# A hybrid attention layer on 8 cores: the shift of the forgetting attention's scores folded into their second pass

## The chip, the cores and the metric

One Trainium2 chip; the program runs on all 8 cores of it. The metric is the device time of the slowest core, in microseconds (us). Each core computes two blocks of 128 query frames of one layer (block c of either half of the sequence) and reads all keys and values that they see. The cores exchange nothing.

## The reference

```python
# x: (1, 2048, 1024) float32, everything in float32
h = rmsnorm(x, pre_attn_g);  proj = h @ w_in
qa, ka, va, qb, kb, vb, f_logit = split(proj)
out_a = swa_sink_mixer(...)             # 8 heads, sliding window
log_f = log_sigmoid(f_logit + fox_forget_b);  F = cumsum(log_f)
# forgetting attention ("fox"), 8 heads of 64:
s = q_t . k_s / sqrt(64) + F[t] - F[s],  s <= t
out_b = softmax(s) @ vb
x = x + rmsnorm(concat(out_a, out_b) @ w_out, post_attn_g)
h = rmsnorm(x, pre_ffn_g)
x = x + rmsnorm(conv_ffn(h), post_ffn_g)
```

## The kernel before

Every product of float32 is made of parts that TensorE multiplies fast: a high part (fp32r) and the low rest. The program is one list per engine, written by hand, with semaphores between them; a wait holds everything behind it on its engine or queue.

The attention stage goes in steps up to about 298 us: projections of the key and value blocks, and between them the sliding-window heads and rough scores whose maxima give each query of the forgetting attention its shift. Each key block is stored to a scratch in device memory (`k_parts`, by head 64 rows of high parts and 64 of low parts; `store_k`, L512 to L518) and loaded again by head.

From about 298 to 397 us the forgetting attention runs, 8 heads of `PER_HEAD` = 6 groups g. A group is two units u, each with one PSUM bank of scores from a ring of five (`SCORE_BANKS`): in groups 0 to 3 of a head ("wide") a unit is one tile of 128 keys by all 260 queries, in groups 4 and 5 ("late") it is two tiles of keys by the 130 queries of the second block. TensorE's loop over g is `fox_score(g)`, then `weigh(g - 2)` (probabilities by values), and once a head `fox_tops(h + 1)`, the transposes of the next head's maxima. `fox_score` makes the scores with a key tile of 128 rows (64 high, 64 low) against `q_hh` (the high queries twice) and `q_ll` (the low queries twice), and takes off the shift with a third matmul: a matrix of -1 (`minus`) times a diagonal of shifts (`fox_shift`), L1572 in wide units, L1566 in late ones.

ScalarE takes the exponential (L961). The probabilities' high part is a copy, by VectorE for even groups (L1281) and ScalarE for odd ones (L934); VectorE makes the low part (L1288). VectorE also reduces the tops to a column (L1209, L1210), makes the diagonal of shifts (L1221, L1222), divides the outputs, and makes the low parts of the first output weights (L1310), each behind ScalarE's high part (`SPLIT_W`, groups 18, 24, 30, 36, and one at the end).

SyncE issues nearly all DMAs. Keys of head h (`load_keys`, L547 to L549) wait until head h - 2 is scored, values (L559 to L561) until it is weighed. Head 1's keys are issued behind the landing of the stores of the last block's first half of heads; then come the stores of the second half, and a wait for all of them (L643), ahead of the loads of head 2. Behind the attention stage stands a barrier of all engines, then the output projection's rest and the gated MLP.

## Time and profile before

| what | value |
|---|---|
| median of 3 runs | 639.68 us (637.36 to 641.49) |
| the profiled execution: its own time / span of its slowest core (core 4) | 635.71 / 634.1 us |
| spans of cores 0 to 7 | 627.5, 629.0, 630.1, 630.3, 634.1, 632.6, 626.9, 628.3 us |
| median span of cores 0 to 3, and 4 to 7 | 629.6, 630.4 us |
| forgetting attention, first score to last weighing (core 4) | 298 to 397 us |

A page tells of one execution on its slowest core; all times are from that span's start. An engine's busy share says how full it is, not whether it sets the end. Matmuls overlap, so their pace is read from the starts of neighbours, not from durations. In the rows below PE is TensorE, PEld its weight loads, DVE VectorE, ACT ScalarE, SPq the DMA queue of SyncE; square brackets at a row's end give the idle time before it and what ended it.

### The profile page before, as it was taken

How to read it: one execution, taken by the hardware profiler on the slowest of the kernel's cores; microseconds unless marked ns; L12 is line 12 of the kernel's file. 1: busy time of each engine (PE TensorE's matmuls, PEld its weight loads, DVE VectorE, ACT ScalarE, POOL GpSimd, SP SyncE). 2: the span in 40 equal slices, each digit the busy share in tenths (PEclk: the TensorE clock that was granted, in tenths of full speed). 3: DMA queues.
4: the chain of work that ended last, by engine and by line, in shares of the span. 5: the costliest groups of instructions: out<-in, count | busy, mean ns of one | idle time of the engine just before them, and what ended most of it. 6: DMA issues, size and time to landing. Idle time of an engine off the chain costs nothing. (4 is left out here: it accounts for less than half of the span.)

```text
span 634.1 us, 14859 instructions; the slowest of 8 cores (626.9 to 634.1 us)
## 1 busy us (share of the span) xinstructions
PE 591.5 (93%) x4684; PEld 570.5 (90%) x4684; DVE 441.6 (70%) x870; ACT 301.0 (47%) x569; POOL 51.6 (8%) x113
## 2 busy tenths in 40 slices
PE   2999998999999999998999999959999999999991
PEld 1689998999999999997999999959999999999991
DVE  2794424556747668767789997575998777787755
ACT  4644323143332333211667766554776555566533
POOL 1015021121102211001000000000000000000000
PEclk9999997999999999999999999998999999999997
DMA  8948956429464543279697784390576555555302
GB/s 227 284 114 239 230 156 194 144 73 281 136 174 134 155 134 89 69 156 238 171 312 206 246 226 141 77 295 3 168 220 211 200 196 180 172 177 180 132 1 67
DMA packets 61299, 107.85 MB, mean 170 GB/s; under 512 B 5512, under 2 KB 43304, under 8 KB 59688
## 3 DMA queue, kind: packets, MB, share of 16 engines
q1 hardware_dynamic: 57960, 104.25, 56.0%
q10 hardware_dynamic: 3264, 2.65, 1.7%
q8 instruction: 41, 0.67, 0.4%
q14 instruction: 34, 0.28, 0.2%
HBM read 86.54 MB, written 20.35 MB: 169 GB/s over the span
## 5 line engine op out<-in xcount | busy, mean ns | idle before, releaser
L1400 PE MATMUL all_banks<-all_parts,front_x_room 128*128 128x256 f32 (+1 forms) x768 | 108.8, 292 | 1.5 <-DVE all_first_parts L1117 1.5
L1400 PEld LDWEIGHTS all_banks<-all_parts,front_x_room 128*128 128x128 f32 x768 | 99.0, 192 | 2.2 <-issue 1.6
L147 PE MATMUL all_banks<-all_room,all_parts 128*128 128x260 f32 x320 | 91.2, 285 | 0.0
L146 PE MATMUL all_banks<-mlp_h_hi,all_parts 128*128 128x260 f32 x272 | 77.9, 286 | 6.0 <-DVE all_room L1883 5.9
L1772 ACT ACTIVATE all_parts<-all_raw 128x1024 fp32r<-128x1024 f32 x57 | 60.2, 1060 | 37.0 <-PE all_banks L148 35.1
L148 PE MATMUL all_banks<-mlp_h_hi,all_parts 128*128 128x260 f32 x272 | 77.7, 285 | 0.0
L1852 DVE TENSOR_TENSOR all_parts<-all_raw,all_parts 128x1024 fp32r<-128x1024 f32 x57 | 69.2, 1217 | 8.4 <-ACT all_parts L1772 8.4
L146 PE MATMUL all_banks<-front_x_room,all_parts 128*128 128x256 f32 (+1 forms) x224 | 70.0, 313 | 0.0
L147 PE MATMUL all_banks<-front_x_room,all_parts 128*128 128x256 f32 (+1 forms) x224 | 66.6, 297 | 0.0
L148 PE MATMUL all_banks<-front_x_room,all_parts 128*128 128x256 f32 (+1 forms) x224 | 66.5, 297 | 0.0
L1198 DVE SCALAR_TENSOR_TENSOR attention_fox_top<-all_banks,front_negF,attention_fox_top 128x130 f32<-128x130 f32 (+1 forms) x116 | 46.5, 409 | 28.8 <-PE all_banks L1510 23.7
L961 ACT ACTIVATE front_own_x<-all_banks,attention_negF 128x130 f32<-128x130 f32 (+1 forms) x128 | 49.3, 422 | 35.6 <-PE all_banks L1572 21.6
L147 PEld LDWEIGHTS all_banks<-all_room,all_parts 128*128 128x128 f32 x320 | 61.2, 191 | 0.0
L146 PEld LDWEIGHTS all_banks<-mlp_h_hi,all_parts 128*128 128x128 f32 x272 | 52.1, 192 | 6.6 <-issue 6.6
L148 PEld LDWEIGHTS all_banks<-mlp_h_hi,all_parts 128*128 128x128 f32 x272 | 52.2, 192 | 0.0
L146 PE MATMUL all_banks<-mlp_m_hi,all_parts 128*128 128x256 f32 x168 | 46.6, 277 | 0.0
L147 PE MATMUL all_banks<-mlp_m_lo,all_parts 128*128 128x256 f32 x168 | 46.5, 277 | 0.0
L148 PE MATMUL all_banks<-mlp_m_hi,all_parts 128*128 128x256 f32 x168 | 46.5, 277 | 0.0
L146 PEld LDWEIGHTS all_banks<-front_x_room,all_parts 128*128 128x128 f32 x224 | 42.2, 189 | 2.2 <-issue 0.6
L147 PEld LDWEIGHTS all_banks<-front_x_room,all_parts 128*128 128x128 f32 x224 | 42.3, 189 | 1.4
L148 PEld LDWEIGHTS all_banks<-front_x_room,all_parts 128*128 128x128 f32 x224 | 42.2, 188 | 1.5
L1288 DVE TENSOR_TENSOR front_x_room<-front_own_x,front_x_room 128x520 fp32r<-128x520 f32 x48 | 33.3, 693 | 10.2 <-ACT front_x_room L934 5.1
(245 smaller groups left out, 1510.7 us busy)
## 6 DMA issues: line engine op xcount, KB each, us to landing
all_raw<-w_a SPq DMA_DIRECT2D x22, 512.0 KB, 5.0
all_raw<-w_g SPq DMA_DIRECT2D x22, 512.0 KB, 4.9
all_raw<-w_down SPq DMA_DIRECT2D x22, 512.0 KB, 4.2
v_parts<-all_first_parts SPq DMA_DIRECT2D x16, 512.0 KB, 3.8
all_parts<-v_parts SPq DMA_DIRECT2D x16, 512.0 KB, 7.7
all_parts<-k_parts SPq DMA_DIRECT2D x15, 512.0 KB, 6.4
all_raw<-w_own SPq DMA_DIRECT2D x14, 512.0 KB, 10.6
front_own_x<-xT SPq DMA_DIRECT2D x6, 1024.0 KB, 6.4
```

Source lines behind the costliest of these rows:

```text
L146: nc.tensor.matmul(out, w_hi, x_hi, start=start, stop=False)
L147: nc.tensor.matmul(out, w_hi, x_lo, start=False, stop=False)
L148: return nc.tensor.matmul(out, w_lo, x_hi, start=False, stop=stop)
L961: i = nc.scalar.activation(fox_prob[:, g % RING, place_of(u, offset, cols)], score_bank(u)[:, offset:offset + cols.stop - cols.start], ACT ...
L1198: nc.vector.scalar_tensor_tensor(top, rough_scores, negF8[:, t, h:h + 1], top, ALU.add, ALU.max).then_inc(side_read, 1)
L1288: nc.vector.tensor_tensor(by_part(g)[:, 1], fox_prob[:, g % RING], by_part(g)[:, 0].bitcast(F32), ALU.subtract).then_inc(fox_lo_done, 1)
L1400: i = nc.tensor.matmul(value_banks(n)[:, e, 0:cols.stop - cols.start], x[:, p % 2, k, t * P:(t + 1) * P], w[:, k, cols], start=first, stop ...
L1772: nc.scalar.activation(w_hi[n % PARTS], raw[:, n % RAWS], ACT.Copy).then_inc(w_hi_done, 1)
L1852: nc.vector.tensor_tensor(w_lo[n % PARTS], raw[:, n % RAWS], w_hi[n % PARTS].bitcast(F32), ALU.subtract).then_inc(w_lo_done, 1)
```

## The change

The second pass of the scores no longer takes the key tile of 128 rows. It takes 65 rows: the 64 high parts of the keys and a row of -1, against the 64 rows of low queries and a row that holds the shifts. So the shift needs no matmul of its own, and the product of low keys and low queries falls away. The high key rows for this lie in four places of their own (`k_rows`) and are loaded a second time from `k_parts`, 2 x 256 KB for each head; for head 0 GpSimd copies one half of them, ScalarE and DMAs bring the other. GpSimd writes the rows of -1.

The row of shifts is made by four transposes of the column of maxima on TensorE, which take one turn of the ring of score banks in each head (`row_bank`, turn 6 of 13), and one VectorE operation on one partition; for head 0 it is made ahead of the loop. The diagonal goes. In group 0 the first pass of both units comes ahead of the second passes. Of a head's groups VectorE now makes the high parts of 0 and 2, ScalarE those of 1, 3, 4 and 5. Only one half of the low queries is loaded. Output weight 3 is split in group 44 and at the end instead of group 36. `load_head(1)` is issued three steps later.

```diff
+    HIGH_BY_DVE = [g for g in range(NG) if g % PER_HEAD in (0, 2)]
+    HIGH_BY_ACT = [g for g in range(NG) if g % PER_HEAD not in (0, 2)]
-    SPLIT_W = {18: 0, 24: 1, 30: 2, 36: 3}
+    SPLIT_W = {18: 0, 24: 1, 30: 2, 44: 3}
+    RING_TURNS, ROW_TURN = 2 * PER_HEAD + 1, 6
...
+        k_rows = [[k_hi[:, 0].rearrange("p j n -> p (j n)"), k_hi[:, 2].rearrange("p j n -> p (j n)")],
+                  [R1[:, 6 * UNIT:7 * UNIT], R1[:, 7 * UNIT:8 * UNIT]]]
...
@@ SyncE
-                        for half in range(2):
+                        for half in range(2 if part == 2 else 1):
...
+                def load_rows_of_keys(h, e):
+
+                    first = BLK if h == 0 and e == 0 else 0
+                    sp.dma_start(k_rows[h % 2][e][0:HD, first:].bitcast(F32),
+                                 dram["k_parts"][h][0:HD, e * S // 2 + first:(e + 1) * S // 2]).then_inc(rows_of_keys_in[h % 2][e], 16)
...
                 def load_first_keys():
 
+                    sp.wait_ge(k_out[0], 64 * (NB - 1 - NOWN))
+                    sp.wait_ge(side_read, TURN[FIRST_SLOT_X] + 1)
+                    load_rows_of_keys(0, 0)
...
                 store_k(NB - 1, 1)
                 for i in range(2):
                     sp.wait_ge(k_out[i], 64 * (NB - NOWN))
+                sp.wait_ge(k_done, (NB - NOWN) * 2)
+                sp.wait_ge(fox_made, 5)
+                for e in range(2):
+                    load_rows_of_keys(1, e)
                 sp.wait_ge(o_done, H)
                 for h in range(2, H):
                     for e in range(2):
                         load_keys(h, e)
+                        load_rows_of_keys(h, e)
...
@@ VectorE
-                def diagonal(h):
...
+                def shift_as_row(h):
+
+                    dve.wait_ge(shift_row, h)
+                    nc.vector.tensor_scalar(q_ll[HD:HD + 1, h], row_bank(h - 1)[0:1, 0:Q], c["F_ref8"][0:1, h:h + 1], None, ALU.add).then_inc(shift_made, 1)
...
-                out_weights_low(OUT_SPLIT - 1)
+                for n in range(3, OUT_SPLIT):
+                    out_weights_low(n)
...
@@ TensorE
+                def fox_shift_row(h):
+
+                    free_bank(h * RING_TURNS + ROW_TURN)
+                    pe.wait_ge(col_done, h + 2)
+                    for e in range(PARTS_OF_OWN):
+                        nc.tensor.transpose(row_bank(h)[0:1, e * QC + HALO:(e + 1) * QC], col[:, e:e + 1], c["ident"][:])
+                    for e in range(PARTS_OF_OWN):
+                        i = nc.tensor.transpose(row_bank(h)[0:1, e * QC:e * QC + HALO], col_halo[:, e:e + 1], c["ident"][0:HALO, 0:HALO])
+                    i.then_inc(shift_row, 1)
...
+                def fox_second_pass(u, h, t, offset, cols):
+                    if t == 0:
+                        pe.wait_ge(shift_made, h + 1)
...
+                    if h and t % HALF == 0:
+                        pe.wait_ge(rows_of_keys_in[h % 2][t // HALF], h // 2 * 16 + (0 if h % 2 == 0 and t else 16))
+                        pe.wait_ge(fox_made, 5)
+                    scores = score_bank(u)[:, offset:offset + cols.stop - cols.start]
+                    rows = k_rows[h % 2][t // HALF][0:HD + 1, t % HALF * P:(t % HALF + 1) * P]
+                    i = nc.tensor.matmul(scores, rows, q_ll[0:HD + 1, h, cols], start=False, stop=t not in NEAR_ENDS)
...
                         if q == 0 and h + 1 < H:
+                            if h == 0:
+                                pe.wait_ge(shift_made, 1)
                             fox_tops(h + 1)
+                        if q == 2 and h + 1 < H:
+                            fox_shift_row(h)
```

**SyncE around the loads of head 1.** Before, from the loads of head 1's keys and values (L549, L561) over the stores of the second half of heads (L516) to the first load of head 2:

```order
L549 DMA all_parts<-k_parts 128x1024 [waits front_k_out0]
L561 DMA all_parts<-v_parts 128x8x128
L549 DMA all_parts<-k_parts 128x1024
L561 DMA all_parts<-v_parts 128x8x128
L516 DMA k_parts<-front_k_hi 64x2x256 [waits front_k_lo_done]
L516 DMA k_parts<-front_k_hi 64x2x256
L516 DMA k_parts<-all_raw 64x2x256 x2
L549 DMA all_parts<-k_parts 128x1024 [waits front_k_out0,front_k_out1,front_o_done,fox_scored]
```

Now (L560 keys, L581 values, L527 stores, L565 the high key rows):

```order
L560 DMA all_parts<-k_parts 128x1024 [waits front_k_out0]
L581 DMA all_parts<-v_parts 128x8x128
L560 DMA all_parts<-k_parts 128x1024
L581 DMA all_parts<-v_parts 128x8x128
L527 DMA k_parts<-front_k_hi 64x2x256 [waits front_k_lo_done]
L527 DMA k_parts<-front_k_hi 64x2x256
L527 DMA k_parts<-all_raw 64x2x256 x2
L565 DMA all_parts<-k_parts 64x1024 [waits front_k_out0,front_k_out1,front_k_done,fox_made]
L565 DMA all_parts<-k_parts 64x1024
L560 DMA all_parts<-k_parts 128x1024 [waits front_o_done,fox_scored]
```

The first two loads of 64 rows are those of head 1; they stand behind the stores and the wait for both halves' landing. Head 1's keys stand ahead of both, as before.

**TensorE in a wide group of head 0 (group 2, with the weighing of group 0 behind it).** Before (L1598 and L1591 weigh):

```order
L1567 MATMUL all_banks<-front_x_room,all_parts 128x260
L1568 MATMUL all_banks<-front_x_room,all_parts 128x260
L1572 MATMUL all_banks<-all_room 128x260
L1567 MATMUL all_banks<-front_x_room,all_parts 128x260
L1568 MATMUL all_banks<-front_x_room,all_parts 128x260
L1572 MATMUL all_banks<-all_room 128x260
L1598 MATMUL all_banks<-front_x_room,all_parts 128x260
L1591 MATMUL all_banks<-front_x_room,all_parts 64x260
L1598 MATMUL all_banks<-front_x_room,all_parts 128x260 x2
L1591 MATMUL all_banks<-front_x_room,all_parts 64x260
L1598 MATMUL all_banks<-front_x_room,all_parts 128x260
L1567 MATMUL all_banks<-front_x_room,all_parts 128x260
```

Now (L1624 first pass, L1639 second pass, L1676 and L1669 weigh, L1602 and L1604 the transposes of the row):

```order
L1624 MATMUL all_banks<-front_x_room,all_parts 128x260
L1639 MATMUL all_banks<-front_x_room,front_k_hi 128x260
L1624 MATMUL all_banks<-front_x_room,all_parts 128x260
L1639 MATMUL all_banks<-front_x_room,front_k_hi 128x260
L1676 MATMUL all_banks<-front_x_room,all_parts 128x260
L1669 MATMUL all_banks<-front_x_room,all_parts 64x260
L1676 MATMUL all_banks<-front_x_room,all_parts 128x260 x2
L1669 MATMUL all_banks<-front_x_room,all_parts 64x260
L1676 MATMUL all_banks<-front_x_room,all_parts 128x260
L1602 MATMUL all_banks<-all_ident,front_col 1x128 x2
L1604 MATMUL all_banks<-all_ident,front_col_halo 1x2 x2
L1624 MATMUL all_banks<-front_x_room,all_parts 128x260
```

The third matmul of each unit is gone, and four transposes stand behind the weighing.

**VectorE in head 3, around its column of maxima.** Before (L1288 low part, L1281 high part, L1209 and L1210 column, L1221 and L1222 diagonal, L1310 output weight):

```order
L1288 TENSOR_TENSOR front_x_room<-front_own_x,front_x_room 128x520
L1281 CAST front_x_room<-front_own_x 128x520
L1288 TENSOR_TENSOR front_x_room<-front_own_x,front_x_room 128x520
L1209 TENSOR_REDUCE front_col<-all_banks 128x2
L1210 TENSOR_REDUCE front_col_halo<-all_banks 2x2
L1221 SCALAR_TENSOR_TENSOR all_room<-front_col,attention_F_ref,all_ident 128x2x128
L1222 SCALAR_TENSOR_TENSOR all_room<-front_col_halo,attention_F_ref,all_ident 2x2x2
L1288 TENSOR_TENSOR front_x_room<-front_own_x,front_x_room 128x520
L1310 TENSOR_TENSOR all_first_parts<-all_raw,all_first_parts 128x1024
L1281 CAST front_x_room<-front_own_x 128x520
L1288 TENSOR_TENSOR front_x_room<-front_own_x,front_x_room 128x520
```

Now (L1326 low part, L1319 high part, L1250 and L1251 column, L1257 row of shifts, L1348 output weight, L1311 maximum):

```order
L1326 TENSOR_TENSOR front_x_room<-front_own_x,front_x_room 128x520
L1319 CAST front_x_room<-front_own_x 128x520
L1326 TENSOR_TENSOR front_x_room<-front_own_x,front_x_room 128x520
L1250 TENSOR_REDUCE front_col<-all_banks 128x2
L1251 TENSOR_REDUCE front_col_halo<-all_banks 2x2
L1326 TENSOR_TENSOR front_x_room<-front_own_x,front_x_room 128x520
L1348 TENSOR_TENSOR all_first_parts<-all_raw,all_first_parts 128x1024
L1319 CAST front_x_room<-front_own_x 128x520
L1326 TENSOR_TENSOR front_x_room<-front_own_x,front_x_room 128x520
L1257 TENSOR_SCALAR front_x_room<-all_banks,attention_F_ref 1x260
L1311 SCALAR_TENSOR_TENSOR attention_fox_top<-all_banks,front_negF,attention_fox_top 128x260
```

The two operations of the diagonal have gone, and the row of shifts comes in behind the high and low parts of group 2 of the head.

## Rows read from the trace of the kernel before

**Rows 1.** The page: span and TensorE's share of it.

```profile
span 634.1 us, 14859 instructions; the slowest of 8 cores (626.9 to 634.1 us)
...
PE 591.5 (93%) x4684; PEld 570.5 (90%) x4684; DVE 441.6 (70%) x870; ACT 301.0 (47%) x569; POOL 51.6 (8%) x113
```

**Rows 2.** One stretch: busy us (count) of each engine, clock, DMA share, GB/s.

```profile
347.00:359.00 12.00, 11.55 (x94) 10.97 (x93) 11.17 (x23) 8.47 (x23) 0.00 (x0) 1.00 0.75 220
```

**Rows 3.** TensorE in order: start, us, line; a wide and a late unit.

```profile
324.19 0.28 PE L1572 MATMUL all_banks<-all_room 128*128 128x260 f32 x1
324.31 0.28 PE L1567 MATMUL all_banks<-front_x_room,all_parts 128*128 128x260 f32 x1
...
330.98 0.28 PE L1566 MATMUL all_banks<-all_room 128*128 128x260 f32 x1
...
331.38 0.28 PE L1568 MATMUL all_banks<-front_x_room,all_parts 128*128 128x130 f32 x1
331.49 0.34 PE L1566 MATMUL all_banks<-all_room 128*128 128x260 f32 x1
```

**Rows 4.** TensorE in a sliding-window head: row transposes; a 65-row weight load.

```profile
276.13 0.38 PE L1455 MATMUL all_banks<-all_ident,front_col 128*1 128x128 f32 x2
...
276.56 0.39 PE L1510 MATMUL all_banks<-all_room,front_k_hi 128*128 128x260 f32 x1
...
L1468 PEld LDWEIGHTS all_banks<-all_room,all_o_hi 65*128 65x128 f32 x32 | 6.6, 207 | 0.0
```

**Rows 5.** VectorE's instructions in order, head 6; then the row operation of L1165.

```profile
374.62 0.40 DVE L1210 TENSOR_REDUCE front_col_halo<-all_banks 2x2 f32<-2x256 f32 x1
...
375.88 0.70 DVE L1288 TENSOR_TENSOR front_x_room<-front_own_x,front_x_room 128x520 fp32r<-128x520 f32 x1
...
377.63 0.43 DVE L1281 CAST front_x_room<-front_own_x 128x520 fp32r<-128x520 f32 x1
378.23 0.70 DVE L1288 TENSOR_TENSOR front_x_room<-front_own_x,front_x_room 128x520 fp32r<-128x520 f32 x1 [0.17 <-DVE front_x_room L1281]
...
L1165 DVE TENSOR_SCALAR all_room<-all_banks,all_heads 1x260 fp32r<-1x260 f32 x8 | 3.8, 479 | 4.5 <-PE all_banks L1457 4.3
```

**Rows 6.** TensorE: the first score unit of heads 1, 2 and 7.

```profile
310.41 0.28 PE L1572 MATMUL all_banks<-all_room 128*128 128x260 f32 x1
...
321.76 0.28 PE L1572 MATMUL all_banks<-all_room 128*128 128x260 f32 x1
...
382.20 0.28 PE L1572 MATMUL all_banks<-all_room 128*128 128x260 f32 x1
```

**Rows 7.** SyncE at head 1, its wait, the landing time of 315.60.

```profile
309.25 1.28 SPq L516 DMA_DIRECT2D k_parts<-all_raw  x2
315.60 0.81 SPq L549 DMA_DIRECT2D all_parts<-k_parts  x2
...
SPq L643 <- DMA k_parts<-all_raw: 4.8, 1, 4.8
...
DMA to landing us min/median/max: 4.7/4.7/4.7
```

**Rows 8.** The same issue, and head 1's first unit, on core 5.

```profile
309.87 1.40 SPq L549 DMA_DIRECT2D all_parts<-k_parts  x2
...
308.79 0.28 PE L1572 MATMUL all_banks<-all_room 128*128 128x260 f32 x1
```

**Rows 9.** TensorE after its longest wait: first matmul, and first at full clock.

```profile
427.39 0.56 PE L146 MATMUL all_banks<-mlp_h_hi,all_parts 128*128 128x260 f32 x1 [5.95 <-DVE all_room L1883]
...
432.07 0.28 PE L146 MATMUL all_banks<-mlp_h_hi,all_parts 128*128 128x260 f32 x1
```

**Rows 10.** ScalarE's wait in the next stage; then DMA in two stretches.

```profile
419.29 1.06 ACT L1772 ACTIVATE all_parts<-all_raw 128x1024 fp32r<-128x1024 f32 x1 [1.82 <-DMA all_raw<-w_g]
...
347.00:356.00 9.00, 8.55 (x70) 8.01 (x68) 8.37 (x18) 6.57 (x17) 0.00 (x0) 1.00 0.96 285
...
274.00:284.00 10.00, 10.00 (x86) 9.70 (x86) 6.32 (x16) 2.06 (x5) 0.00 (x0) 1.00 0.96 191
```

More of the change, by code:

```diff
@@ L423, in attention @@
         first_keys = a.sem("first_keys")
+        rows_copied = a.sem("rows_copied")
+        rows_of_keys_in = [[a.sem(f"rows_of_keys_in{i}{e}") for e in range(2)] for i in range(2)]
+        shift_row, shift_made = a.sem("shift_row"), a.sem("shift_made")
         out_w_hi, out_w_lo = a.sem("out_w_hi"), a.sem("out_w_lo")
@@ L1578, in weigh @@
+                def fox_score(g):
+                    if g == 0:
+                        for tile in tiles(g):
+                            fox_first_pass(*tile)
+                        for tile in tiles(g):
+                            fox_second_pass(*tile)
+                        return
+                    for tile in tiles(g):
+                        fox_first_pass(*tile)
+                        fox_second_pass(*tile)
                 def weigh(g):
```

185 lines of the change are left out of this document (105 added, 80 removed).

## The prediction

> **What bounds the kernel now.** I read the page first: TensorE is busy for 93% of a span of 634.1 us [rows 1]. So a matmul taken away is worth its time only where nothing else is nearly as full. The change lies in the forgetting attention, 299 to 397 us, so the table of stretches comes next. In a head there TensorE is busy for 11.55 of 12 us, VectorE for 11.17, ScalarE for 8.47 [rows 2]: two engines are close to the bound, the third has room. TensorE's first unit of heads 1, 2 and 7 stands at 310.41, 321.76 and 382.20 [rows 6]: head 1 takes 11.35 us, heads 2 to 6 12.1 on average. The stretch of that table lies in heads 4 and 5, two of the three with an output weight to split (L1310); what VectorE doesn't work there it waits on itself, so in heads 3 to 5 it sets the pace.
>
> **What goes from TensorE.** A matmul of 260 columns starts 0.12 us after the one before it, whatever its 0.28 us of duration says [rows 3]. A head has 8 wide units, each with one shift matmul less: 8 x 0.12 = 0.96 us. Its 4 late units are different: from one unit's shift matmul to the next is 0.51 us, and matmuls of 130 columns follow at 0.11 [rows 3], as the weight loads allow; the four that stay take 0.44, so a late unit gives 0.07, four 0.28. Sum 1.24 us. The second pass loads 65 rows by 128 columns. A load of that shape takes 207 ns in the sliding-window heads [rows 4], no less than a full one, so nothing more is gained, and I take the same pace as now. Added in heads 0 to 6: four transposes of the row, 276.13 to 276.56, 0.43 us [rows 4]. Net 0.81 us for these heads, 1.24 for head 7.
>
> **What goes from VectorE.** From the halo's reduction to the next low part is 1.26 us (374.62 to 375.88) [rows 5]; without the two diagonal operations it would be the reduction's own step, about 0.35, so 0.9 goes. The high part of a head's group 4 goes to ScalarE: 377.63 to 378.23 is 0.60 for such an operation and the wait behind it [rows 5]. The row of shifts comes in: one partition by 260, 0.48 us by L1165 [rows 5], of which some 0.4 counts. Net 1.1 us a head. ScalarE takes one copy more (0.6 us) in a head where it has 3.5 free [rows 2], which costs nothing; in head 7 it also splits one more weight unit (1 us), for which I set 0.25 against the gain.
>
> **Waits inside a head.** TensorE's transposes wait for the column of maxima, VectorE's row operation waits for the transposes, and the unit five turns on waits for that. Ahead of the first stands a whole weighing, ahead of the second a low and a high part on VectorE, so both cost nothing; if that cover were gone, the 0.5 us of one such operation a head would stand on the path, 3.5 us in all.
>
> **By heads.** Head 1 is TensorE's: 0.8. Head 2: 0.9. Heads 3 to 5 are VectorE's: 3.3. Head 6 also loses the low part of output weight 3 (1.2 us of VectorE) but is then held by TensorE: 1.5. Head 7: 1.0. Sum **7.5 us**. Head 0 doesn't count, because of what follows.
>
> **The wait that comes in.** SyncE issues the rows of head 1 only behind the stores of the last key block and the wait for both their landings (the order list of SyncE). Now that wait is the L643 one: stores issued to 310.53, wait 4.8 us, so 315.33; the load behind it stands at 315.60 [rows 7]. TensorE needs the rows in the second pass of head 1's first unit, now at 310.3 [rows 6]. The load of 512 KB at 315.60 landed after 4.7 us [rows 7]. One of 256 KB is at best 0.9 us shorter at 285 GB/s [rows 10], at worst the same, as it writes half the partitions: 3.8 to 4.7, and I take 3.8. So TensorE goes on at 319.1, **8.8 us** later than now; behind it on its queue stands everything else, and VectorE and ScalarE run dry. What head 0 gives or loses (its first exponentials come some 0.6 us later, since both first passes go ahead of the second ones, and the POOL copies of head 0's rows have to be there at its group 4) vanishes in this wait.
>
> **The clock.** TensorE's longest wait now is 5.95 us, and after it the clock is at 1.2 GHz: 21 matmuls from 427.39 to 432.07 [rows 9], 4.7 us for what takes 2.5 at 0.12. The new wait is longer, so **2.1 us** more.
>
> **The tail.** VectorE gets a low part of 1.2 us more ahead of the barrier; TensorE has its own output matmuls up to there, so of the bounds 0 and 1.2 I take 0.1. SyncE's load of w_g's first tile waits for that low part: it moves from head 6 to the end of the stage, ahead of the loads of the next stage, among them the one that ScalarE waits 1.82 us for at 419.29, with TensorE waiting behind it [rows 10]. 0.52 MB at 285 GB/s is 1.8 us, about half of it in an idle queue: **0.9**, bounds 0 and 1.8.
>
> **Sum on core 4.** -7.5 + 8.8 + 2.1 + 0.1 + 0.9 = +4.4: a span of 638.5 for 634.1. But how late the stores land is each core's own. On core 5 the load stands at 309.87, head 1 at 308.79 [rows 8]: there the wait is 309.6 + 3.8 - 308.7 = 4.7, the sum -1.8 and up to 0.3 with the clock. Had the late core been one of an ordinary span (630.4), its 634.8 would be +0.7. Between +0.7 and +4.4 I take +2.5. The profiled execution's own time was 635.71 and the median of the runs shown is 639.68: I set the sum on the median, **642 us**.
>
> **Rivals.**
> *No wait at head 1.* The stores land earlier (with half of the low queries no longer loaded, the queue is 0.26 MB shorter) or the rows come in time. Against it: even on core 5 the load is issued behind head 1's start. Then -7.5 + 1.0 = -6.5: 633 us.
> *The DMA queue becomes the bound.* Each head loads 0.52 MB more. From 347 to 356 the queue moved its 2.5 MB at a share of 0.96 and 285 GB/s; the loads of queries into 64 partitions, 274 to 284, had the same share and 191 GB/s [rows 10]. At 191 the rows take 2.7 us a head, 9.2 + 2.7 = 11.9 against a head of 10.5 to 11.3. Over heads 2 to 7 it falls behind by some 6 us; the values have 3 us and more of room, so 3 to 4 us stay: 646. At 285 GB/s it is 11.0 a head and costs nothing. The Trainium skill (SBUF - State Buffer, Door 1: The DMA port swizzle) has partitions 0 to 63 on 8 of 16 ports, so half the bandwidth; the two rates of this trace are in the ratio 0.67, with smaller rows in the slower one. This rival ends on the far side, and decides from about 250 GB/s down.
> *The gain is half of it.* High parts by ScalarE come one exponential later, and the low part that hangs on them waits, and with it the weighing: one copy of 0.53 us in each of seven heads, 3.7 us less gain, 645.5. For it speaks that TensorE already waits for low parts now and then; against it that VectorE works off other things first.
>
> **Numbers.** Wait as forecast, with the cores' spread: 0.62, own range 638.5 to 646. No wait or a short one: 0.16. DMA-bound: 0.13. Half the gain: 0.09. About 1% (6.4 us) is what a measurement of this kernel can tell from none: faster needs the first rival nearly whole, 0.12; slower takes half of the second, half of the third and the forecast's edge, 0.15; within 1% 0.73. Range 634 to 648.
>
> **What would show it.** In the profile after: TensorE idle for 4 to 9 us ahead of head 1's second pass, released by a DMA of key rows, with the granted clock at half behind it; heads of 10.5 us (1, 2, 6) and 11.2 (3 to 5), for 11.35 to 12.3; score units of two matmuls at 0.12; DMA share at 0.85 to 0.95 in 323 to 383; ScalarE's wait on w_g near 420 longer. Wrong it is if TensorE doesn't stop at head 1 (faster then), or if it waits for keys or values in later heads (slower).

## The result

The changed kernel takes 647.11 us (median of 15 runs, 641.88 to 652.51), the kernel before 637.97 (15 runs). The ratio is **1.0148, with a 95% interval of 1.0119 to 1.0178: slower by 1.5%**, 9.1 us of the medians. I had forecast +0.4%, within 1%. The time lies inside the range of 634 to 648, but that is luck: it got there by a cause that the prediction has at a fifth of its size, while the wait that made up most of its sum stayed away.

Some executions have cores at a lower clock behind the forgetting attention, with either kernel; ratios, and times given without one below, leave them out, and for before_noshift65 and before_stall this hit the profiled execution, so of these only that stage is used.

The page of the changed kernel answers to [rows 1]; below its busy shares stands the granted clock in 40 slices of 16 us:

```profile
span 641.4 us, 14797 instructions; the slowest of 8 cores (637.4 to 641.4 us)
...
PE 597.8 (93%) x4620; PEld 573.7 (89%) x4620; DVE 440.8 (69%) x854; ACT 305.0 (48%) x578; POOL 55.9 (9%) x116
...
PEclk9999999999999999996698799978989999999997
```

TensorE has 64 matmuls fewer and is busy for 6.3 us longer. Four of the slices with 6 to 8 (288 to 320 and 336 to 368 us) are new and lie in the forgetting attention. Of those behind it, the 8 at 433 us belongs to the known wait [rows 9]; the 7 at 417 and the 8 at 465 are short stretches of the lower clock named above, 0.81 for 8 to 15 us each on all cores. The table of stretches of core 4 shows the first; the last row answers to [rows 2]:

```profile
299.00:311.00 12.00, 11.69 (x54) 11.22 (x55) 5.54 (x10) 4.61 (x13) 0.32 (x1) 0.50 0.73 208
311.00:323.00 12.00, 11.59 (x82) 10.62 (x80) 7.38 (x15) 7.13 (x20) 0.00 (x0) 0.82 0.95 235
...
347.00:359.00 12.00, 11.10 (x66) 10.43 (x67) 8.05 (x16) 6.72 (x16) 0.00 (x0) 0.72 1.08 261
```

The first two stretches in the kernel before:

```profile
299.00:311.00 12.00, 10.51 (x84) 10.01 (x85) 8.77 (x19) 7.57 (x20) 0.00 (x0) 1.00 0.59 161
311.00:323.00 12.00, 11.88 (x105) 11.70 (x103) 9.60 (x19) 8.39 (x23) 0.00 (x0) 1.00 0.78 234
```

From 299 to 311 TensorE is at 1.2 GHz while it is busy for 11.69 of 12 us: 54 matmuls, where before had 84 and, in the next stretch, 105. From 347 to 359 the clock is at 0.72, and all others follow: VectorE 8.05 for 11.17, ScalarE 6.72 for 8.47.

To see what was lost to what, I cut the stage of each core at the first matmul of each head. With the idle time that the profile puts ahead of TensorE's instructions and the granted clock c of the head, head = idle + work + lost, work = (time - idle) x c and lost = (time - idle) x (1 - c). Mean over the 8 cores, in us, for all profiled kernels of this text. Each row is one execution; the kernels built on the one before differ by up to 1 us in lost clock with nothing in their edits to account for it, so a smaller difference tells nothing:

| kernel | stage | work | idle | lost clock | head 0 | head 1 | heads 2-7 |
|---|---|---|---|---|---|---|---|
| before | 94.1 | 89.4 | 4.3 | 0.4 | 12.3 | 11.4 | 70.4 |
| changed (after) | 102.4 | 81.9 | 9.6 | 10.9 | 18.2 | 12.6 | 71.6 |
| before_noshift | 92.0 | 82.0 | 8.6 | 1.4 | 12.4 | 10.8 | 68.9 |
| before_neither | 90.1 | 81.8 | 7.6 | 0.8 | 10.5 | 11.2 | 68.4 |
| before_lag3 | 90.6 | 84.8 | 5.3 | 0.4 | 10.6 | 11.3 | 68.6 |
| before_rows65 | 94.1 | 89.9 | 3.3 | 1.0 | 12.4 | 11.4 | 70.4 |
| before_rows64 | 194.0 | 114.2 | 1.2 | 78.6 | 24.5 | 28.1 | 141.4 |
| before_stall | 94.2 | 89.6 | 3.9 | 0.7 | 12.5 | 11.4 | 70.3 |
| before_noshift65 | 91.6 | 82.0 | 7.7 | 1.9 | 11.9 | 10.7 | 69.0 |
| before_noshift65_stall | 92.8 | 81.9 | 7.8 | 3.0 | 13.1 | 10.8 | 68.9 |
| after_rows128 | 101.9 | 82.1 | 13.4 | 6.3 | 15.0 | 16.3 | 70.6 |
| after_third | 103.9 | 90.1 | 8.3 | 5.4 | 14.1 | 17.2 | 72.5 |
| after_third_rows | 100.3 | 89.8 | 6.0 | 4.6 | 14.2 | 11.6 | 74.5 |
| after_rows_first | 102.7 | 82.0 | 9.6 | 11.0 | 18.2 | 12.3 | 72.2 |
| after_start | 102.5 | 81.6 | 9.4 | 11.5 | 18.3 | 13.0 | 71.3 |
| after_ahead | 103.7 | 82.3 | 9.6 | 11.8 | 18.3 | 14.2 | 71.2 |
| after_ahead_rows128 | 100.7 | 83.3 | 13.0 | 4.4 | 14.0 | 14.6 | 72.1 |
| after_highs | 101.2 | 83.4 | 8.7 | 9.1 | 18.3 | 12.1 | 70.8 |
| after_lag3 | 97.8 | 78.7 | 10.8 | 8.3 | 18.1 | 11.8 | 67.9 |
| after_all | 97.5 | 79.8 | 12.8 | 4.9 | 15.9 | 11.4 | 70.2 |

The first two lines are the result: the work is 7.5 us less, as intended; 5.3 us come back as waits, and 10.5 us go to the clock. Together +8.3. The spans of the profiled cores grow by 9.2 us in the mean: the stage starts 1.7 earlier, and some 1.4 and 1.2 are added behind it, ahead of and behind TensorE's first matmul of the MLP. (The stage runs from the first to the last first pass, 298.0 to 391.8 before and 292.8 to 397.1 after on core 4.)

The small steps show in TensorE's order on core 4 (a wide unit, late units, the row's transposes), against [rows 3, 4]:

```profile
326.90 0.28 PE L1639 MATMUL all_banks<-front_x_room,front_k_hi 65*128 65x260 f32 x1
327.02 0.28 PE L1624 MATMUL all_banks<-front_x_room,all_parts 128*128 128x260 f32 x1
327.14 0.28 PE L1639 MATMUL all_banks<-front_x_room,front_k_hi 65*128 65x260 f32 x1
...
329.41 0.38 PE L1602 MATMUL all_banks<-all_ident,front_col 128*1 128x128 f32 x2
...
329.84 0.39 PE L1624 MATMUL all_banks<-front_x_room,all_parts 128*128 128x260 f32 x1
...
331.69 0.27 PE L1639 MATMUL all_banks<-front_x_room,front_k_hi 65*128 65x130 f32 x1
331.80 0.28 PE L1624 MATMUL all_banks<-front_x_room,all_parts 128*128 128x130 f32 x1
```

The two passes follow at 0.12 and 0.11 us, and the transposes take 0.43: all three as taken.

The wait at head 1 isn't where I had put it. SyncE and TensorE of core 4, against [rows 7], with SyncE's wait for the stores:

```profile
301.36 1.47 SPq L527 DMA_DIRECT2D k_parts<-all_raw  x2
307.41 1.13 SPq L565 DMA_DIRECT2D all_parts<-k_parts  x2
...
SPq L664 <- DMA k_parts<-all_raw: 4.3, 1, 4.3
...
311.80 0.56 PE L1639 MATMUL all_banks<-front_x_room,all_parts 65*128 65x260 f32 x1 [0.33 <-issue]
```

SyncE does wait 4.3 us for the stores, and the rows are issued behind them. The first landed after 4.0 us, at 311.4 (I had taken 3.8), but 8.2 us earlier than forecast, since SyncE came to them at 307.4 and not at 315.6. And head 0 now takes 18.2 us, so they are there just in time for 311.80. With the 12.3 us of before, head 1 would have begun at about 305.1 and waited some 6 us: an estimate from these rows.

Where the clock falls is the start of the stage. TensorE's waits of 0.3 us and more there, on core 4, changed kernel:

```profile
291.27 0.36 PE L1553 MATMUL all_banks<-all_room,front_k_hi 128*128 128x260 f32 x1 [0.31 <-DVE attention_fox_top L1239]
292.32 0.38 PE L1715 MATMUL all_banks<-all_ident,front_col 128*1 128x128 f32 x2 [0.69 <-DVE front_col_halo L1251]
294.47 0.36 PE L1624 MATMUL all_banks<-front_x_room,all_parts 128*128 128x260 f32 x1 [1.28 <-DVE attention_fox_top L1239]
299.31 0.56 PE L1676 MATMUL all_banks<-front_x_room,all_parts 128*128 128x260 f32 x1 [1.15 <-DVE front_x_room L1326]
```

And the kernel before, same core:

```profile
297.40 0.36 PE L1510 MATMUL all_banks<-all_room,front_k_hi 128*128 128x260 f32 x1 [0.30 <-DVE attention_fox_top L1198]
...
299.16 0.36 PE L1572 MATMUL all_banks<-all_room 128*128 128x260 f32 x1 [0.67 <-DVE all_room L1222]
299.96 0.36 PE L1567 MATMUL all_banks<-front_x_room,all_parts 128*128 128x260 f32 x1 [0.44 <-DVE attention_fox_top L1198]
```

The matmul at 294.47 takes 0.36 us; those behind it take the 0.56 of half clock. That is 1.4 us of such waits before (0.30 + 0.67 + 0.44) and 2.3 now ahead of the fall (0.31 + 0.69 + 1.28). These waits don't bring the fall by themselves. On core 3 of the changed kernel the same three (0.32, 0.69, 1.25) passed at full clock, and it fell at 300.5, behind one of 2.56; and in the kernel before the clock fell in the same place on cores 0 and 2 of 8, for 3.4 us. Core 3 of the changed kernel, then core 2 of before:

```profile
299.62 0.36 PE L1676 MATMUL all_banks<-front_x_room,all_parts 128*128 128x260 f32 x1 [2.56 <-DVE front_x_room L1326]
...
297.40:300.80 3.40, 3.40 (x18) 3.39 (x16) 2.69 (x6) 2.80 (x7) 0.00 (x0) 0.50 0.25 71
```

What has changed is that it now falls on all eight cores, and for 14 to 24 us.

The wait at 299.31 is for VectorE, and the rows show why it is late (VectorE, then GpSimd, core 4):

```profile
296.41 1.37 DVE L1319 CAST front_x_room<-front_own_x 128x520 fp32r<-128x520 f32 x1 [1.49 <-ACT front_own_x L1002]
297.88 0.97 DVE L1326 TENSOR_TENSOR front_x_room<-front_own_x,front_x_room 128x520 fp32r<-128x520 f32 x1
298.77 1.09 DVE L1143 TENSOR_TENSOR all_raw<-all_raw,front_k_hi 128x512 fp32r<-128x512 f32 x1
...
295.69 1.80 POOL L788 MEMSET all_parts<- 1x2048 f32 x1
297.69 1.63 POOL L792 CAST front_k_hi<-all_parts 64x512 fp32r<-64x512 f32 x2 [0.20 <-POOL all_parts L788]
```

The cast takes 1.37 us beside GpSimd's memset, 0.43 without it [rows 5], and ends 0.29 behind the memset's end; the low part takes 0.97 beside GpSimd's copy, for 0.70. The Trainium skill (SBUF - State Buffer, SBUF: two separate sides) says that VectorE and GpSimd share a pair of ports, which one instruction can hold to its end while the other is blocked; VectorE needs the pair in its 2-port modes, or with two inputs in SBUF against a GpSimd operation that reads SBUF. The durations fit that; no run here takes GpSimd's work away.

### The profile page after: what moved, and what is told of

Its sections match the earlier page's. It is cut to its first block and busy times, and to the rows that moved or that the text cites. A ratio compares the mean times of both kernels' runs of the same rounds, so it can differ in the third digit from the quotient of the medians.

```text
span 641.4 us, 14797 instructions; the slowest of 8 cores (637.4 to 641.4 us)
## 1 busy us (share of the span) xinstructions
PE 597.8 (93%) x4620; PEld 573.7 (89%) x4620; DVE 440.8 (69%) x854; ACT 305.0 (48%) x578; POOL 55.9 (9%) x116
## 5 line engine op out<-in xcount | busy, mean ns | idle before, releaser
L1443 PE MATMUL all_banks<-all_parts,front_x_room 128*128 128x256 f32 (+1 forms) x768 | 106.6, 288 | 0.0
L1443 PEld LDWEIGHTS all_banks<-all_parts,front_x_room 128*128 128x128 f32 x768 | 97.0, 188 | 0.5
L146 PEld LDWEIGHTS all_banks<-mlp_h_hi,all_parts 128*128 128x128 f32 x272 | 52.9, 194 | 6.6 <-issue 6.6
L148 PEld LDWEIGHTS all_banks<-mlp_h_hi,all_parts 128*128 128x128 f32 x272 | 52.9, 195 | 0.0
L1326 DVE TENSOR_TENSOR front_x_room<-front_own_x,front_x_room 128x520 fp32r<-128x520 f32 x48 | 33.5, 698 | 21.7 <-ACT front_x_room L976 16.5
L1676 PE MATMUL all_banks<-front_x_room,all_parts 128*128 128x260 f32 x144 | 37.6, 320 | 7.6 <-DVE front_x_room L1326 7.2
L146 PEld LDWEIGHTS all_banks<-front_x_room,all_parts 128*128 128x128 f32 x224 | 42.2, 189 | 2.2 <-issue 0.6
L147 PEld LDWEIGHTS all_banks<-front_x_room,all_parts 128*128 128x128 f32 x224 | 42.3, 189 | 1.4
## 6 DMA issues: line engine op xcount, KB each, us to landing
all_raw<-w_own SPq DMA_DIRECT2D x14, 512.0 KB, 10.5
```

Source lines behind the costliest of these rows:

```text
L146: nc.tensor.matmul(out, w_hi, x_hi, start=start, stop=False)
L147: nc.tensor.matmul(out, w_hi, x_lo, start=False, stop=False)
L148: return nc.tensor.matmul(out, w_lo, x_hi, start=False, stop=stop)
L1326: nc.vector.tensor_tensor(by_part(g)[:, 1], fox_prob[:, g % RING], by_part(g)[:, 0].bitcast(F32), ALU.subtract).then_inc(fox_lo_done, 1)
L1443: i = nc.tensor.matmul(value_banks(n)[:, e, 0:cols.stop - cols.start], x[:, p % 2, k, t * P:(t + 1) * P], w[:, k, cols], start=first, stop ...
L1676: i = nc.tensor.matmul(to, hi_one, probs[:, e], start=t == 0 and e == 0, stop=False)
```

## Experiments

Theory A: the pass over 65 rows brings the clock down. B: the waits at the new start do. C: the saving comes back as waits, because high parts by ScalarE come an exponential later. The ratios below are each to the kernel before on the same chip; these are other chips than the one of the result, the kernel before takes some 630 us on them, and the changed kernel itself wasn't run there.

**after_rows128**: the changed kernel with all 128 rows in the second pass.

```
+ nc.gpsimd.memset(q_ll[HD:P].bitcast(F32), 0.0)
- rows = k_rows[...][0:HD + 1, ...];  q_ll[0:HD + 1, h, cols]
+ rows = k_rows[...][:, ...];         q_ll[:, h, cols]
```

> The changed kernel, with its second score pass over all 128 rows of the array: rows 66 to 128 of the moving operand are zero, so nothing else is computed, and the extra zeroing is on GpSimd ahead of the stage. Theory A (the pass over 65 rows is what the clock falls with: in the changed kernel 296 to 312 us ran at 0.50 and 347 to 371 at 0.72 to 0.86 while TensorE was busy): granted clock back at about 0.98, no half-clock stretch behind the start of the forgetting stage, 635 to 640 us, ratio to before 0.995 to 1.003. Theory B (the short waits at the new start of the stage bring the clock down, and the rows have no part in it): still near 647 us, ratio 1.012 to 1.018, clock 0.96. Theory C (the loss is high parts by ScalarE that come one exponential later): unchanged too, 647 us.

Measured: 1.0169 (1.0150 to 1.0188), no gain. The lost clock falls from 10.9 to 6.3 us and head 0 from 18.2 to 15.0, but head 1 rises from 12.6 to 16.3. The first stretch of half clock lasts 3.4 us on four cores and 10.2 on the others, where it was 13.7 to 23.9. More rows do shorten it; something else takes its place.

**before_rows64** and **before_rows65**: the kernel before with a shorter second pass.

```
- nc.tensor.matmul(scores, k_hl[...][:, keys], q_ll[:, h, cols], ...)
+ nc.tensor.matmul(scores, k_hl[...][0:HD, keys], q_ll[0:HD, h, cols], ...)        # rows64
+ nc.tensor.matmul(scores, k_hl[...][0:HD + 1, keys], q_ll[0:HD + 1, h, cols], ...)  # rows65
```

> The kernel before, with its second score pass over 64 rows in place of 128 (leaves out the product of the low parts of keys with the low parts of queries); three matmuls a tile remain, no wait is moved. Theory A (few rows in the second pass bring the clock down): stretches of half clock appear in the forgetting stage and the time rises by 5 to 10 us, ratio 1.008 to 1.016; since a third, full matmul a tile stays, it may be only half of that. Theories B and C: nothing is changed in start, waits or high parts, so 638 us, ratio 1.000 +- 0.002, clock 0.985.

> The kernel before, with its second pass over rows 1 to 65 of the array in place of 128 (leaves out 63 of the 64 rows of the low-by-low product), start, waits and the shift matmul as they are. With 64 rows the clock stood at half through the whole stage (745 us). If it is the number of rows in use that holds the clock down, one row more changes little: 700 to 745 us. If it is something of the 64-row form alone, and the changed kernel's fall comes from its waits: 638 us at a clock of 0.985, ratio 0.998 to 1.003. In between, as the changed kernel's own loss of the clock (10.9 us a core) would have it with a full third matmul beside: ratio 1.005 to 1.015.

Measured: 64 rows 736.50 us (one run) against 630.3, 17% more; 65 rows 0.9996 (0.9982 to 1.0011). One row decides. With 64 (core 4):

```profile
347.00:359.00 12.00, 12.00 (x43) 9.46 (x43) 4.79 (x10) 4.17 (x10) 0.00 (x0) 0.50 0.44 136
...
340.08 0.47 PE L1568 MATMUL all_banks<-front_x_room,all_parts 64*128 64x130 f32 x1
340.49 0.47 PE L1567 MATMUL all_banks<-front_x_room,all_parts 128*128 128x130 f32 x1
```

TensorE is busy for all of the 12 us and yet at half clock, for most of the stage; and 0.41 us from one matmul of 130 columns to the next is well over the 0.22 that half clock would make of 0.11. The Trainium skill (TensorEngine Tiling (Array Packing), Key Properties) says that changing the tiling mode drains the engine, and under Available Configurations it has row tiling with 64 rows each. The pace agrees, and the 65-row pass shows none of it; why the clock stays down with 64 rows isn't shown. So 65 rows alone, beside two full matmuls, don't bring the clock down: theory A in its plain form is refuted.

**after_start** and **after_ahead**: two edits of the start. after_start issues the first group tile by tile as all others; after_ahead gives TensorE the first passes of two groups ahead of and behind the first row's transposes and moves the tops of head 1 a group back.

```
- if g == 0:  all first passes, then all second passes            # after_start
+ if g == 0:  first passes of group 0; first_row(); first passes of group 1   # after_ahead
+ if g < 2:   second passes of group g
```

> The changed kernel, with the first group of the first head issued tile by tile as all others (first pass, second pass), in place of all first passes ahead of the first second pass. Theory B (the pattern of short waits at the new start brings the clock down): the half-clock stretch of 20 us at the start shortens to the 5 us of before, 640 us, ratio 1.003. Theory A: the half clock stays, 647 us, ratio 1.013 to 1.018. Theory C: 647 us too.

> The changed kernel, second pass of 65 rows as it is. The first passes of groups 0 and 1 of head 0 go ahead of and behind the first row's transposes, and the tops of head 1 come a group later, so that TensorE has work in the waits of 0.69 and 1.28 us that stood just ahead of the half clock (core 4, 292.3 and 294.5). Theory B' (idle at the new start brings the clock down at 295, and the 65-row pass then keeps it down): the clock stays at 1.00 in head 0, the stage takes 102.4 - 7 = about 95 to 96 us in the mean over the cores, the time falls to 639 to 641 us, ratio 1.003 to 1.006. Theory A alone (the 65-row pass brings the clock down by itself): half clock in head 0 all the same, ratio 1.013 to 1.017.

Measured: 1.0167 (1.0142 to 1.0191) and 1.0193 (1.0156 to 1.0231). The clock falls at the same place, head 0 takes 18.3 in both. The edit of after_ahead left waits of 1.03 and 0.52 us at that place, so B isn't excluded, but these edits don't help.

**after_highs**: high parts shared between the engines as before.

```
- HIGH_BY_DVE = [g ... if g % PER_HEAD in (0, 2)]
+ HIGH_BY_DVE = [g ... if g % 2 == 0]
```

> The changed kernel, with the high parts of the probabilities split between VectorE and ScalarE as before (every even group by VectorE, every odd one by ScalarE). Theory C (with five of eight groups by ScalarE the low parts come one exponential later, and TensorE waits for them 13 times in 315 to 395 us for 6.0 us): these waits shrink, time falls by 3 to 6 us to 641 to 644 us, ratio 1.005 to 1.010. Theories A and B: VectorE becomes the later one of the two, time unchanged or 1 to 3 us longer, ratio 1.013 to 1.019.

Measured: 1.0151 (1.0129 to 1.0172), as the changed kernel itself. TensorE's waits for low parts fall from 8.1 to 6.0 us a core, but 0.9 of waiting for late maxima comes in. C in its plain form isn't it.

What a removed matmul is worth at all, **before_noshift** and **before_neither** tell: the kernel before without the shift matmul, and without VectorE's diagonal too.

```
- nc.tensor.matmul(scores, minus[:], fox_shift[...], ...)     # both
- diagonal(0) ... diagonal(h + 1)                             # neither
```

> The kernel before without the shift matmul (leaves the shift out; the exponential takes a small scale and a fixed bias so that it stays finite); VectorE still makes the diagonal, and the second pass keeps 128 rows. What the removed matmul alone is worth. If TensorE's work is the bound of the stage: 12 tiles of the wide kind by 0.12 us in a head, 8 heads, so 8 to 9 us faster, 0.986 to 0.988. Theory C' (VectorE and the chain of score, exponential, high and low part are as near to the bound, so that TensorE's saving comes back as waits for low parts): 2 to 5 us faster, and waits for low parts of 2.0 us a core in the kernel before rise to 4 to 7 us.

> As before_noshift, and without the two operations of VectorE that make the diagonal (leaves the shift out): the whole gain of the change with nothing paid for it. My prediction took 7.5 us for heads 1 to 7. Theory C': the waits for low parts stay above 3 us a core also here, and the gain is 4 to 6 us, ratio 0.990 to 0.994; if VectorE was the bound behind TensorE, the gain is the full 8 to 10 us, ratio 0.984 to 0.988.

Measured: 0.9981 (0.9964 to 0.9997) and 0.9969 (0.9947 to 0.9991). So the matmuls and the diagonal, taken away with nothing put in their place, bring 0.3%, some 2 us, where I had counted 7.5. (The high part of a head's group 4, which I had also counted, stays with VectorE here.) In the profiles of before_neither head 0 gives 1.8 us of the stage and heads 1 to 7, the ones of my sum, 2.2. The table shows why: in before_noshift the work falls by 7.4 us and idle time rises by 4.3. Heads 3 to 5 take 12.3, 12.2 and 12.3 us, before 12.2, 12.3 and 12.4. Core 3 of before_noshift, and who waits for whom from 323 to 383:

```profile
347.00:359.00 12.00, 10.65 (x83) 9.66 (x82) 11.03 (x23) 8.12 (x21) 0.00 (x0) 1.00 0.69 209
...
PE all_banks L1593 <- DVE front_x_room L1288: 2.9, 7, 0.6
...
DVE front_x_room L1288 <- DVE front_x_room L1281: 2.6, 15, 0.2
```

TensorE has 1.35 us of room; VectorE is at 11.03 and waits mostly for itself. With the diagonal gone VectorE is down to 10.42, and the heads still take 12.3, 12.0 and 12.3. My reading is that what is left is the round of score, exponential, high and low part, which has to fit into two groups.

**before_lag3** and **after_lag3** give that round three groups.

```
- RING, LAG = 4, 2
+ RING, LAG = 4, 3
```

> The kernel before with the same edit, as the control: TensorE waited 2.0 us a core for low parts there, and the clock was at 1.00 throughout. 0 to 2 us faster, ratio 0.997 to 1.002.

> The changed kernel, with weighing three groups behind scoring in place of two (LAG 2 to 3; one group later at the end). Theory C (the matmuls saved come back as waits of TensorE for low parts, 8.1 us a core, and these waits also bring the dips of the clock behind 340 us): waits fall from 8.1 to 1 to 3 us, dips in heads 3 to 6 go, the half clock in head 0 stays; time falls by 4 to 8 us, ratio 1.003 to 1.009. If VectorE or ScalarE are the bound by themselves, the wait only moves: ratio 1.013 to 1.017.

Measured: 0.9971 (0.9944 to 0.9998), and 1.0137 (1.0088 to 1.0185). The waits for low parts are gone in both, but in heads 4 and 5 TensorE waits for late maxima. Core 3, before_lag3 and then after_lag3, the second row of each from 335 to 371:

```profile
347.00:359.00 12.00, 10.87 (x95) 10.64 (x94) 10.97 (x23) 8.39 (x22) 0.00 (x0) 1.00 0.79 214
...
PE all_banks L1528 <- DVE attention_fox_top L1273: 3.1, 3, 1.1
```

```profile
347.00:359.00 12.00, 10.41 (x88) 9.71 (x88) 10.95 (x22) 9.11 (x24) 0.00 (x0) 1.00 1.07 266
...
PE all_banks L1571 <- DVE attention_fox_top L1311: 3.6, 3, 1.5
```

So the round isn't all of it. Head 3 falls to 11.6 us in before_lag3 and 11.3 in after_lag3, but heads 4 and 5 stay at 12.3 and take 12.1: there VectorE is the fullest engine and the one that TensorE waits for. With the lag, heads 2 to 7 of the changed kernel take 67.9 us against 68.6 of before_lag3 and 71.6 without it: about 0.7 us is what the change is worth there once the clock holds. Its dips behind head 1 are gone on six of eight cores, with 3.6 us of waits in heads 3 to 5 for 4.8, while the half clock of head 0 stays.

What keeps the clock down? Three runs rebuild the changed kernel in the kernel before: **before_noshift65** has its pair of passes (128 and 65 rows, no third matmul), **before_stall** a longer wait ahead of the tops of head 1, **before_noshift65_stall** both. **after_third** goes the other way and puts a third, idle matmul of 128 rows back into the wide tiles.

```
+ if h == 0: pe.wait_ge(k_copied, (NB - NOWN) * 2)            # stall, ahead of fox_tops(1)
+ if t < HALF: nc.tensor.matmul(scores, idle_rows[:], idle_cols[:, 0, cols], start=False, stop=False)   # third
```

> The kernel before without the shift matmul (leaves the shift out, small scale and fixed bias in the exponential) and with its second pass over 65 rows; start, diagonal and waits as before. So each tile has the two matmuls of the changed kernel, 128 and 65 rows, at the start of before. before_noshift took 92.0 us of stage with 1.4 us of lost clock. Theory D (the changed kernel's pair of passes, 128 and 65 rows without a third of 128 beside them, is what keeps the clock down once it has fallen, and the fall itself comes from the waits at the start): the clock falls here on those cores where it also fell in before_noshift, and stays down longer: 3 to 8 us lost in the mean, ratio 1.002 to 1.010. If the pair of passes has no part in it: 1 to 2 us lost, ratio 0.997 to 1.000.

> The kernel before with one added wait of TensorE, ahead of the tops of head 1, for VectorE's last copy of keys (about 1 us more idle, at the place where the changed kernel waits 1.28 us). Theory D: the clock falls on more cores in head 0, and comes back in some 3 us of half clock as on cores 0 and 2 of before, since all passes are over 128 rows: ratio 1.001 to 1.005, lost clock 1.5 to 3 us in the mean. If waits there have no part: the wait alone, ratio 1.000 to 1.002.

> Both edits together in the kernel before (leaves the shift out). Theory D: the changed kernel's fall is rebuilt in the kernel before: half clock from about 295 us for 15 us or more on all cores, 8 to 11 us of lost clock in the mean, head 0 at 17 to 19 us in place of 12.3, ratio 1.010 to 1.016. Otherwise under 3 us of lost clock, and the cause lies in something else of the changed kernel (its transposes, GpSimd's work beside VectorE's).

> The changed kernel with a third, idle matmul of 128 rows put back into each wide tile (a block of minus ones against zeros), so that TensorE does about as much as in before and nothing else moves. Theory D: the clock comes back within some us of its fall; lost clock 10.9 to 2 to 5 us, and the time is no longer than without it in spite of 8 us more work of TensorE, ratio 1.008 to 1.015. If the rows in use have no part in it: the work adds up, ratio 1.020 to 1.028.

Measured: lost clock 1.9, 0.7 and 3.0 us, for the last a ratio of 0.9999 (0.9969 to 1.0029). The added wait made hardly any idle time (3.9 us a core for 4.3), since VectorE came soon after. With both edits cores 0 and 4 have the long form, 6.0 and 7.7 us lost, head 0 at 15.7 and 15.8 us; six cores lose 0 to 3.1. Core 4 of that run, at half clock for nearly all of 299 to 311:

```profile
299.00:311.00 12.00, 12.00 (x63) 11.95 (x62) 5.12 (x10) 5.36 (x14) 0.00 (x0) 0.54 0.71 193
```

So the pair alone can stay at half clock for long with TensorE busy throughout, but it doesn't always fall into it. And 65 rows aren't needed for that. Core 4 of before_noshift, with both passes over 128 rows, was at half clock for 10.2 us with TensorE busy throughout, and its head 0 took 15.3 us:

```profile
298.50:308.70 10.20, 10.20 (x49) 10.20 (x50) 3.77 (x8) 4.39 (x12) 0.00 (x0) 0.50 0.82 216
```

after_third: head 0 takes 14.1 us, 4.1 less, and the first half clock lasts 3.4 to 6.8 us, though TensorE has 8.2 us more work in the stage. Ratio 1.0200 (1.0171 to 1.0230), since head 1 takes 17.2. That is in part the wait that I had forecast, 2.0 to 5.1 us by core. On core 1 (SyncE, then TensorE):

```profile
307.80 1.11 SPq L565 DMA_DIRECT2D all_parts<-k_parts  x2
...
313.16 0.56 PE L1643 MATMUL all_banks<-all_room 128*128 128x260 f32 x1 [5.12 <-DMA all_parts<-k_parts]
```

Heads 0 and 1 together take 30.8 us in the changed kernel, 31.3 with 128 rows and 31.3 with the third matmul. **after_rows_first** and **after_third_rows** issue the rows of head 1 ahead of the last stores and of head 1's values.

```
+ sp.wait_ge(k_done, ...); sp.wait_ge(fox_made, 5); load_rows_of_keys(1, 0); load_rows_of_keys(1, 1)
  store_k(NB - 1, 1)
+ load_values(1, 0); load_values(1, 1)
```

> The changed kernel with the rows of keys of head 1 issued ahead of the last store of keys and ahead of head 1's values. My prediction put 8.8 us on the wait for these rows. Where the half clock of head 0 already covers them (head 1's second pass waited 0.3 us in the profile of the changed kernel), nothing comes of it: ratio 1.013 to 1.018, the same half clock. If the rows were what head 1 waited for in the timed runs: 2 to 5 us faster, ratio 1.007 to 1.012.

> after_third (an idle third matmul of 128 rows in each wide tile) with the same order of transfers. after_third had head 0 at 14.1 us in place of 18.2, but head 1 at 17.2 in place of 12.6, of which 3.4 us of waiting for rows of keys and the clock that fell behind it. If this is the prediction's wait, laid bare by the faster head 0: head 1 falls to 12 to 13 us, the stage from 103.9 to 99 to 100 us, ratio 1.010 to 1.014. If the transfers are bound by the volume of the queue, not by the place of their issue, the wait only shrinks by 1 or 2 us or moves to the values: ratio 1.015 to 1.020.

Measured: 1.016 (1.0041 to 1.0278) with the same half clock and head 1 at 12.3 for 12.6; and 1.0137 (1.0048 to 1.0226) with head 1 at 11.6 in place of 17.2. The intervals are wide; the heads are plain. In head 1 the wait is worth 5.6 us with the clock that falls behind it. In the stage 3.6 are left of that (103.9 to 100.3), since heads 2 to 7 go from 72.5 to 74.5 with new dips of the clock. In the changed kernel the half clock of head 0 hides the wait.

Two combinations: **after_ahead_rows128** (128 rows, after_ahead, rows ahead of the last stores but behind head 1's values) and **after_all** (the same and LAG 3).

> As after_ahead, and with the second pass over 128 rows (zeros below the row of shifts) and the rows of keys of head 1 loaded ahead of the last store of keys. With 128 rows alone the clock's loss fell from 10.9 to 6.3 us a core, but head 1 then waited 3.5 us for its rows of keys. Theory A and B' together: clock at 1.00 through almost the whole stage, no wait at head 1; stage = 82 (work at full clock) + 8 (waits for low parts) + 1 = 91 to 93 us against 94.1 before and 102.4 after; ratio to before 0.995 to 1.000. Theory C: the waits for low parts stay at 8 us a core here.

> The changed kernel with all four edits: second pass over 128 rows, the first passes of two groups and a later first row at the start, the rows of keys of head 1 ahead of the last store, and weighing three groups behind. after_lag3 had 78 us of work at full clock, 10 us of waits and 8.5 us of lost clock in a stage of 97.8 us; the rows and the start took the lost clock to 4.4 us. Expected: 78 + 10 to 12 + 1 to 4 = 90 to 93 us of stage, ratio to before 0.993 to 1.000, so no better than before_lag3 (0.997).

Measured: 640.08 and 640.62 us in two runs of the first, with no interval, against 629.6 to 631.6 of before, stage 100.7; 1.0118 (1.0093 to 1.0143) for the second, stage 97.5. The lost clock is at 4.4 and 4.9, but TensorE waits 4.4 and 5.0 us a core for DMAs, so the transfers come in as the next wait. The one kernel with the whole computation that is faster than before is before_lag3, by 0.3%.

## Why the prediction was wrong

- **Bound.** That VectorE sets the pace in heads 3 to 5 holds in part: with the round relaxed (before_lag3) heads 4 and 5 stay at 12.3 us and TensorE waits for VectorE. But relieving VectorE by 0.6 us alone (before_neither) leaves heads 3 to 5 at 12.0 to 12.3. What I left out beside it is the round through ScalarE and VectorE; no run relieves both engines and gives the round three groups at full clock, so how much is the round's isn't shown.
- **TensorE's saving.** Right in size: 0.12 and 0.11 us of pace, 0.43 of transposes, 7.5 us of work in the mean; my terms give 0.81 x 7 + 1.24 = 6.9.
- **VectorE's saving and "by heads", 7.5 us: mis-sized.** The diagonal was set at 0.9 us a head; VectorE's busy time falls from 11.03 to 10.42 in 12 us without it. Above all the saving doesn't reach the time: before_neither gains about 2 us, 2.2 in heads 1 to 7. The statement that the waits inside a head cost nothing missed the low parts: TensorE waits for them 13 times from 315 to 395 us on core 4, for VectorE, which waits for ScalarE:

```profile
PE all_banks L1676 <- DVE front_x_room L1326: 6.0, 13, 0.8
...
DVE front_x_room L1326 <- ACT front_x_room L976: 10.4, 8, 3.4
```

- **The wait that comes in, 8.8 us on core 4 and 4.7 on core 5: right in mechanism, too large, and hidden.** In after_third it is 4.0 us on core 4, 3.9 on core 5 and 3.4 in the mean, 5.6 of head 1 with the clock behind it. The landing was right (4.0 for 3.8); the issue time, taken from the trace of before, was 8.2 us late on core 4, whose stage began 5.2 us earlier in the changed kernel. In the changed kernel itself the wait is hidden, 0.1 us a core. "What head 0 gives or loses vanishes in this wait" is true the other way round: the wait vanished in what head 0 lost.
- **The clock, 2.1 us: the step that failed.** From one wait of 5.95 us I took that only a wait of that length brings half clock, and for some 4.7 us. Here it falls behind waits of 0.31, 0.69 and 1.28 us, stays for 14 to 24 us with TensorE busy, and comes back in later heads: 10.5 us more lost than before, five times the 2.1. The fall at the start of head 0 stood in the trace of before already, on cores 0 and 2. I never asked what a changed mix of matmuls does to it.
- **The tail, +0.1 and +0.9.** From the last first pass to TensorE's first matmul behind its long wait it is 427.39 - 391.8 = 35.6 before and 433.23 - 397.1 = 36.1 after, so +0.5 on core 4; in the mean over the cores it is 34.6 and 36.1, some +1.4, and 1.2 more come in behind it, which I hadn't; there the stretch at 0.81 from 470 us on has a part. ScalarE's wait there is 3.21, for w_a, where it was 1.82 [rows 10].

```profile
433.23 0.56 PE L146 MATMUL all_banks<-mlp_h_hi,all_parts 128*128 128x260 f32 x1 [5.88 <-DVE all_room L1971]
...
423.06 1.06 ACT L1860 ACTIVATE all_parts<-all_raw 128x1024 fp32r<-128x1024 f32 x1 [3.21 <-DMA all_raw<-w_a]
```

- **Rivals.** "The DMA queue becomes the bound" ended near the time (646) but not by its mechanism: the share did go to 0.95 to 1.08 from 311 on, and TensorE waited 0.1 us a core for it. It comes nearer in the quicker variants, where TensorE waits 4.4 and 5.0 us a core for DMAs. Loads of 256 KB into 64 partitions took 8.2 us to land in the median, those of 512 KB into 128 took 8.3: by the Trainium skill (SBUF - State Buffer, Door 1: The DMA port swizzle) 64 partitions reach half the ports. The two medians agree with that only roughly, as both contain time in the queue; with little ahead of it, 256 KB landed after 4.0 us where 512 KB had taken 4.7 [rows 7]. "The gain is half of it" had the waits right and the reason wrong, by after_highs.

**What stays open.** That the pair of passes without a third full matmul prolongs the half clock is shown from the changed kernel's side (10.9 to 5.4 with the third, to 6.3 with 128 rows), and only in part from the other: 2 of 8 cores of before_noshift65_stall, and 1 of 8 of before_noshift, which has 128 rows in both. No edit brought the time back to that of before. What makes the clock fall on every core (at 294 to 296 us on seven, at 300.5 on core 3) isn't settled: the new start has longer waits, single-column transposes and GpSimd beside VectorE, and no run took away each by itself.

## What to carry to other kernels

Ahead of removing work from one engine, price the removal on the chip by leaving the work out, with nothing in its place: here that ceiling was 0.3%, since the other engines and the way through them were as near to the bound. TensorE's clock is a cost of its own: here a new start of the stage with waits of 0.3 to 2.6 us in a row had half clock behind it for 14 to 24 us on every core. Look at the granted clock in the new place first. When two delays lie one behind the other, a repair of the first shows the second in full, so repair both before judging either.

## What the runs showed that I had not expected

- TensorE at half clock while busy for 11.69 of 12 us, and for 12.00 of 12 in before_rows64 for most of a stage.
- 64 rows against 65: 736.50 us against 630.5, and 0.41 us between matmuls of 130 columns where 0.22 would be the pace at that clock.
- An idle matmul added to each wide tile made head 0 shorter by 4.1 us (and head 1 longer by 4.6).
- VectorE's cast of 0.43 us took 1.37 beside GpSimd's memset.
